# Third stage of a streaming encoder step: three weight products in fp32 on the weights as loaded, in place of three products of a hi/lo split

## The chip, the cores and the metric

The kernel runs on all 8 cores of one Trainium2 chip. Each core computes the same program on its own tokens: 64 rows of the prompt and the 16 rows of one sampled sequence, 80 rows together. The metric is device time in microseconds of the slowest core, the median over the runs. Engines are called as in the profile: PE (TensorE), DVE (VectorE), ACT (ScalarE), POOL (GpSimd), SP (SyncE, here a queue that issues DMAs).

## The reference, cut to what matters

```python
merged = sigmoid(ga) * (ya @ w_branch_fox) + sigmoid(gb) * (yb @ w_branch_band)
x = x + g1 * (merged @ w_out)
xf = _rmsnorm(x, norm_ffn) * (1 + sc2) + sh2
...
q = (xb @ w_query).reshape(PEER_BLOCK, PEER_HEADS, 2, PEER_HALF)
s = jnp.einsum('thcd,hcnd->thcn', q, sub_keys)
s1, i1 = lax.top_k(s[:, :, 0], PEER_TOPK)
s2, i2 = lax.top_k(s[:, :, 1], PEER_TOPK)
cand = (s1[..., :, None] + s2[..., None, :]).reshape(...)
top_s, top_c = lax.top_k(cand, PEER_TOPK)
```

All is float32 with a model width of 2048. The chosen 128 experts of each token (8 heads times 16) are then gathered and applied, which is the fourth stage.

## The kernel before, in words

The kernel has four stages, each a block of its own in the program, with a barrier between two. The first makes the adaLN rows and the normalised input, the second projects, attends and writes the gate rows to DRAM, the third is the one that the change touches (`third_stage`), the fourth (`expert_stage`) gathers two expert rows for each of 80 times 128 choices and is fed by indirect DMAs that POOL issues.

**The weight stream.** All weights come as tiles of 128x1024 fp32 (512 KB) in one order (`plan`, in `build`). SP issues their DMAs (`WeightStream.load`, L143) into a ring of 8 buffers, `weight_raw`. A tile is of a kind. A "whole" tile is read by PE from `weight_raw` (`next_whole`), and its buffer is free once PE has used it (`whole_used`). A tile of kind "dve" or "pool" is split: ACT rounds it to fp32r into `weight_hi` (`round`, L157), DVE or POOL subtracts to get `weight_lo` (`subtract`, L168), and `weight_raw` is free after the subtraction (`divided`). There are 3 pairs of hi and lo. PE takes such a tile with `next_split` and gives it back with `split_used`.

**The product.** `wide_product` and `wide_tile` (L406 to L408) compute 80x512 of output from one 128-row chunk of the left side and 128x512 of weights, two chunks a tile, with three fp32r matmuls each: x_hi by w_hi, x_hi by w_lo, x_lo by w_hi.

**The third stage before.** On PE in this order:
- branch product: 8 output blocks of 80x512, each from 4 tiles of `w_branch` (32 tiles, split by DVE), with the left side `y_hi`, `y_lo` made from `y_t` by ACT (L1035) and DVE (L1079). DVE multiplies each block by the sigmoid of its gate (L1088 to L1092) into `merged`. ACT makes the sigmoids (L1039) when the gate rows have come in.
- `merged` is transposed (L980) and split to `m_hi` and `m_lo` by DVE (`split_own`, L1067 and L1073).
- output product: 4 blocks from 8 tiles of `w_out` each (32 tiles, split by DVE), then gate, residual and norm (DVE L1102 to L1122, ACT L1045 and L1048), transpose and split again.
- query product: 4 blocks from 8 tiles of `w_peer_query` each (32 tiles, split by POOL). After each block DVE copies it to `q_rows` (L1188, which lies in `merged`), PE transposes it (L1003), DVE copies that to `q_t` (L1190), PE multiplies by the sub-keys (L1010), DVE copies the scores (L1192, into `gate_sigmoid`), and DVE picks the best (`retrieve`, L1140 to L1184).
- two late adaLN blocks, 16 whole tiles (L214), then the transposes of the expert numbers (L1019) and gates (L1023) and the end of the stage.

PSUM results go through two slots of two banks. `take_slot` lets PE write slot number u only when `out_read` shows that number u - 2 was read.

What sets the order around the change is this code, written out by hand for each engine; engines meet only by semaphores. The third stage's SP queue first issues the gate rows, the own rows, the adaLN rows, the norm gain (L961) and the sub-keys (L962), and then the weight tiles; 8 tiles of `w_branch` have been issued before the stage begins.

Of the kernel before, what the change touches and what calls it, by code (L numbers as in the profile page):

```python
# [915 lines left out]
def third_stage(c, inp, ws, ada, k, y_t, gate_rows, x_own, idx_t, gate_t, x_norm, ada_rows):  # L916

    nc = c.nc
    with ExitStack() as tmp:
        sb = lambda name, shape, dt=F32: c.sb(name, shape, dt, tmp)  # L920
        y_hi, y_lo = (sb(f"y_{n}", [P, 2, H, OWN], F32R) for n in ("hi", "lo"))
        m_hi, m_lo = (sb(f"mixed_{n}", [P, DC, OWN], F32R) for n in ("hi", "lo"))
# [24 lines left out]
        sem = {n: c.sem(f"third_{n}") for n in ("y_hi", "y_lo", "gated", "scaled", "x2", "squares", "root", "xn", "modulated", "split",  # L947
                                                  "shifted", "step", "exp", "found")}
        end = len(ws.plan)
        ada.late = ada_rows  # L950
        with nc.Block() as block:
# [14 lines left out]
            def _(pe):  # L966
                own = lambda buf: lambda i: buf[:, i, :]
# [20 lines left out]
                pe.wait_ge(sem["split"], 4)  # L988
                for n in range(NBLK):
                    a, _ = c.take_slot(pe)  # L990
                    wide_product(ws, pe, a[0:OWN, :], own(m_hi), own(m_lo), WIDE_TILES)

                turn_own(x_norm, sem["modulated"])
                pe.wait_ge(sem["split"], 8)
                pe.wait_ge(small_in, 48)
                for n in range(NBLK):
                    a, _ = c.take_slot(pe)
                    wide_product(ws, pe, a[0:OWN, :], own(m_hi), own(m_lo), WIDE_TILES)
# [12 lines left out]
                    mm.then_inc(c.out_ready, 1)  # L1011
                    c.count_fill()
# [15 lines left out]
            @block.gpsimd  # L1028
            def _(pool):
                ws.subtract(pool, "pool", end)  # L1030

            @block.scalar
            def _(act):
                at = ws.mix_from
                act.activation(y_hi[:], y_t[:], ACT.Copy).then_inc(sem["y_hi"], 1)  # L1035
                ws.round(act, at + SPLIT)
# [3 lines left out]
                at += 2 * NBLK * (H // KPT) + NBLK * WIDE_TILES  # L1040
                ws.round(act, at + SPLIT)
# [7 lines left out]
                for n in range(NBLK):  # L1049

                    ws.round(act, min(at + (n + 2) * WIDE_TILES + SPLIT, at + NBLK * WIDE_TILES))
                    act.wait_ge(sem["shifted"], n + 1)
                    act.activation(best[:, 2 * n:2 * n + 2], best[:, 2 * n:2 * n + 2], ACT.Exp).then_inc(sem["exp"], 1)

            @block.vector
            def _(dve):
                def read(op):
                    op.then_inc(c.out_read, 1)

                def split_own(first):  # L1060

                    for half in range(2):
                        slot = c.full_slot(dve)
                        for j in range(2):
                            at = slice(half * 8 + j * 4, half * 8 + j * 4 + 4)
                            src = slot[j][:, 0:4 * OWN].rearrange("p (i t) -> p i t", t=OWN)
                            op = dve.tensor_copy(m_hi[:, at, :], src)  # L1067
                        op.then_inc(sem["split"], 1)
                        dve.wait_ge(sem["split"], first + 2 * half + 1)
                        for j in range(2):  # L1070
                            at = slice(half * 8 + j * 4, half * 8 + j * 4 + 4)
                            src = slot[j][:, 0:4 * OWN].rearrange("p (i t) -> p i t", t=OWN)
                            op = dve.tensor_tensor(m_lo[:, at, :], src, m_hi[:, at, :].bitcast(F32), ALU.subtract)  # L1073
                        op.then_inc(sem["split"], 1)
                        dve.wait_ge(sem["split"], first + 2 * half + 2)
                        dve.sem_inc(c.out_read, 1)

                dve.wait_ge(sem["y_hi"], 1)
                dve.tensor_tensor(y_lo[:], y_t[:], y_hi[:].bitcast(F32), ALU.subtract).then_inc(sem["y_lo"], 1)  # L1079
                tiles = ws.mix_from  # L1080
                for g in range(2 * NBLK):
                    tiles += H // KPT
                    ws.subtract(dve, "dve", tiles + 1)
# [9 lines left out]
                split_own(0)  # L1093
                dve.wait_ge(small_in, 48)
                dve.wait_ge(ada_in, 16)
                for n in range(NBLK):

                    at = slice(n * WIDE, (n + 1) * WIDE)
                    tiles += WIDE_TILES
                    ws.subtract(dve, "dve", tiles + 1)  # L1100
# [23 lines left out]
                split_own(4)  # L1124
# [233 lines left out]
def build(nc, inp, proj, logf, y_out):  # L1358
    with ExitStack() as ctx:
# [25 lines left out]
        for array, kind in (("w_branch", "dve"), ("w_out", "dve"), ("w_peer_query", "pool")):  # L1385
            plan += [(kind, inp[array][i]) for i in range(inp[array].shape[0])]
# [141 lines left out]
```

## Time and profile before

| what | value |
|---|---|
| median of 3 runs | 1752.46 us (1751.91 to 1820.87) |
| span of the profiled execution, its slowest core | 1747.8 us |
| outside the span, against the median | 4.7 us |
| spans of the 8 cores | 1733.4 to 1747.8 us |
| mean granted clock of the two dies | 0.934 and 0.936 |
| PE busy | 1426.5 us, 82% |
| DVE busy | 684.8 us, 39% |
| ACT busy | 367.9 us, 21% |
| POOL busy | 415.2 us, 24% |

The profiled execution has only its span as a time of its own. The third stage runs from 938 to 1223 us on the slowest core. Busy time counts what an engine computes; issuing a DMA, waiting and branching are not in it. In a row of a timeline, the text in brackets at the end is the idle time before the instruction and what ended it.

### The profile page before, as it was taken

The numbers are of one execution on the slowest core, as the hardware profiler recorded it, in microseconds if no ns is written. First come the engines' busy times: TensorE is split into PE (matmuls) and PEld (weight loads), VectorE is DVE, ScalarE is ACT, GpSimd is POOL, SyncE is SP. The second block draws the span as 40 slices with busy tenths as digits, with TensorE's granted clock in tenths as the row PEclk, the third lists the DMA queues.
The fourth block names the chain that finished last, engine by engine and source line by source line (L and its number), as shares of the span: only waits on it lengthen the run. The fifth ranks groups of instructions, "written<-read, shape, count | busy, mean of one in ns | idle before, by whom it ended". The sixth has DMA issues, their size and how long they took to land. (4 is left out here: it accounts for less than half of the span.)

```text
span 1747.8 us, 17336 instructions; the slowest of 8 cores (1733.4 to 1747.8 us)
## 1 busy us (share of the span) xinstructions
PE 1426.5 (82%) x7204; PEld 871.2 (50%) x7204; DVE 684.8 (39%) x945; ACT 367.9 (21%) x447; POOL 415.2 (24%) x276
## 2 busy tenths in 40 slices
PE   2875899999999998799986786656666766999997
PEld 0323468777877877677763453332444443222221
DVE  0035640112233233222354688587677777000002
ACT  0104440102122222122243555420111111000001
POOL 0005022322222222222210002852432333323330
PEclk9997888889999999999998898878899999999999
DMA  9888667657766636755459987634999999999995
GB/s 299 299 293 265 204 193 222 211 183 241 220 244 209 200 111 205 240 210 170 168 174 277 334 265 255 192 98 155 296 340 332 344 337 337 343 334 342 333 344 193
DMA packets 105342, 437.45 MB, mean 250 GB/s; under 512 B 16184, under 2 KB 16448, under 8 KB 84416
## 3 DMA queue, kind: packets, MB, share of 16 engines
q1 hardware_dynamic: 72800, 260.14, 46.1%
q0 software_dynamic: 23040, 167.78, 28.2%
q10 hardware_dynamic: 9424, 8.42, 1.6%
q8 instruction: 57, 0.93, 0.2%
q14 instruction: 21, 0.17, 0.0%
HBM read 430.72 MB, written 5.57 MB: 250 GB/s over the span
## 5 line engine op out<-in xcount | busy, mean ns | idle before, releaser
L168 POOL TENSOR_TENSOR weight_lo<-weight_raw,weight_hi 128x1024 fp32r<-128x1024 f32 x98 | 243.3, 2500 | 785.2 <-ACT weight_hi L157 785.2
L157 ACT ACTIVATE weight_hi<-weight_raw 128x1024 fp32r<-128x1024 f32 x258 | 272.5, 1059 | 664.0 <-PE psum L408 203.0
L168 DVE TENSOR_TENSOR weight_lo<-weight_raw,weight_hi 128x1024 fp32r<-128x1024 f32 x160 | 217.8, 1382 | 95.1 <-ACT weight_hi L157 94.3
L1281 PE MATMUL psum<-expert_rows,group_weights 128*32 128x512 f32 x640 | 245.0, 598 | 7.4 <-DVE group_weights L1328 5.7
L421 PE MATMUL psum<-xm_hi,weight_hi 128*128 128x264 f32 x1056 | 225.1, 296 | 17.1 <-POOL weight_lo L168 15.2
L421 PE MATMUL psum<-xm_lo,weight_hi 128*128 128x264 f32 x1056 | 222.0, 293 | 0.0
L421 PE MATMUL psum<-xm_hi,weight_lo 128*128 128x264 f32 x1056 | 221.6, 293 | 0.0
L1317 DVE CUSTOM_DVE_ANT_0 expert_rows<-expert_rows,psum 128x2048 f32<-128x2048 f32 x80 | 183.0, 2288 | 66.3 <-DMA expert_rows<-in_expert_u,expert_index 64.6
L1271 PE MATMUL psum<-token_hi,pick_token 128*128 128x512 f32 x320 | 135.6, 424 | 85.7 <-DVE hidden L1317 76.7
L214 PE MATMUL psum<-weight_raw,const_cond 128*32 128x512 f32 x768 | 148.5, 661 | 55.0 <-DMA weight_raw<-in_w_ada 29.0
L421 PEld LDWEIGHTS psum<-xm_hi,weight_hi 128*128 128x128 f32 x1056 | 172.0, 199 | 28.7 <-issue 26.5
L421 PEld LDWEIGHTS psum<-xm_lo,weight_hi 128*128 128x128 f32 x1056 | 171.9, 198 | 0.0
L421 PEld LDWEIGHTS psum<-xm_hi,weight_lo 128*128 128x128 f32 x1056 | 171.5, 198 | 0.0
L1281 PEld LDWEIGHTS psum<-expert_rows,group_weights 128*32 128x32 f32 x640 | 63.3, 110 | 188.7 <-issue 151.1
L864 DVE COPY kv_new<-psum 128x16 f32<-128x16 f32 x32 | 5.6, 175 | 314.5 <-PE psum L421 314.5
L1272 PE MATMUL psum<-token_lo,pick_token 128*128 128x512 f32 x320 | 127.1, 397 | 0.0
L1271 PEld LDWEIGHTS psum<-token_hi,pick_token 128*128 128x128 f32 x320 | 60.8, 190 | 131.7 <-DVE hidden L1317 110.3
L1256 POOL DMA_INDIRECT expert_rows<-in_expert_v,expert_index x80 | 75.1, 939 | 174.9 <-PE psum L1281 158.2
L1256 POOL DMA_INDIRECT expert_rows<-in_expert_u,expert_index x80 | 76.6, 958 | 162.7 <-DVE hidden L1317 161.0
L214 PEld LDWEIGHTS psum<-weight_raw,const_cond 128*32 128x32 f32 x768 | 27.3, 116 | 157.1 <-DMA weight_raw<-in_w_ada 81.5
L406 PE MATMUL psum<-weight_hi,xm_hi 128*80 128x512 f32 x192 | 81.4, 424 | 24.3 <-DVE weight_lo L168 23.1
L1333 DVE COPY weight_raw<-psum 128x512 f32<-128x512 f32 x4 | 2.5, 684 | 246.9 <-PE psum L1281 246.9
(229 smaller groups left out, 1321.0 us busy)
## 6 DMA issues: line engine op xcount, KB each, us to landing
weight_raw<-in_w_ada SPq DMA_DIRECT2D x192, 512.0 KB, 8.4
weight_raw<-in_w_kv SPq DMA_DIRECT2D x64, 512.0 KB, 8.4
weight_raw<-in_w_gate SPq DMA_DIRECT2D x64, 512.0 KB, 7.1
weight_raw<-in_w_query_in SPq DMA_DIRECT2D x32, 512.0 KB, 5.4
weight_raw<-in_w_branch SPq DMA_DIRECT2D x32, 512.0 KB, 8.6
weight_raw<-in_w_out SPq DMA_DIRECT2D x32, 512.0 KB, 5.8
weight_raw<-in_w_peer_query SPq DMA_DIRECT2D x32, 512.0 KB, 4.4
x_features<-in_x_features SPq DMA_DIRECT2D x4, 1056.0 KB, 20.8
```

The source lines that it names most:

```text
L157: act.activation(self.hi[j % SPLIT][:], self.raw[:, n % RAW], ACT.Copy).then_inc(self.rounded, 1)
L168: eng.tensor_tensor(self.lo[j % SPLIT][:], self.raw[:, n % RAW], self.hi[j % SPLIT][:].bitcast(F32), ALU.subtract).then_inc(self.divided[w ...
L214: mm = pe.matmul(bank[q * QUAD:(q + 1) * QUAD, :], self.cond_act[:, chunk, :], w[:, kk * WIDE:(kk + 1) * WIDE], start=(chunk < 4), stop=(c ...
L406: pe.matmul(out, x_hi(chunk), w_hi[:, at], start=(chunk == 0), stop=False, skip_group_check=True)
L421: mm = pe.matmul(out[h][:, 0:HALF], w[:, at], x[:, chunk, h * HALF:(h + 1) * HALF], start=(chunk == 0 and j == 0), stop=(chunk == DC - 1 a ...
L864: dve.tensor_copy(new[:, r, m // 2, h, :], a[:, 0:TS])
L1256: pool.indirect_dma_start(out=rows[:, i % RING, :], out_offset=None, in_=table, in_offset=bass.IndirectOffsetOnAxis(ap=idx_t[:, t:t + 1], ...
L1271: pe.matmul(out, one, x_hi[:, at], start=True, stop=False)
L1272: mm = pe.matmul(out, one, x_lo[:, at], start=False, stop=True)
L1281: mm = pe.matmul(c.bank(n)[g * QUAD:(g + 1) * QUAD, :], wide_w[:, t, :], rows[:, i % RING, n * WIDE:(n + 1) * WIDE], start=(t < GROUPS), s ...
L1317: dve.tensor_tensor_reduce(out=rows[:, t % RING, :], in0=rows[:, t % RING, :], in1=c.bank(4 * (t % 2), 4), scale=1.0, scalar=0.0, op0=ALU. ...
L1333: dve.tensor_copy(sums[:, at], c.bank(n)).then_inc(copied, 1)
```

## The change

The tiles of `w_branch`, `w_out` and `w_peer_query` become whole tiles. A new function reads them from `weight_raw`, with the unsplit left side:

```diff
+def whole_product(ws, pe, out, x, tiles):
+    for i in range(tiles):
+        w = ws.next_whole(pe)
+        for kk in range(KPT):
+            chunk = i * KPT + kk
+            mm = pe.matmul(out, x(chunk), w[:, kk * WIDE:(kk + 1) * WIDE], start=(chunk == 0),
+                           stop=(chunk == tiles * KPT - 1), skip_group_check=True)
+        mm.then_inc(ws.whole_used, 1)
+    ws.c.full_at.append((ws.whole_used, ws.count[ws.at - 1] + 1))
...
-        for array, kind in (("w_branch", "dve"), ("w_out", "dve"), ("w_peer_query", "pool")):
-            plan += [(kind, inp[array][i]) for i in range(inp[array].shape[0])]
+        for array in ("w_branch", "w_out", "w_peer_query"):
+            plan += [("whole", inp[array][i]) for i in range(inp[array].shape[0])]
+            whole += inp[array].shape[0]
```

On PE the three products call it, and the waits for the splits go:

```diff
-                pe.wait_ge(sem["y_lo"], 1)
...
-                    wide_product(ws, pe, a[0:OWN, :], lambda i: y_hi[:, r, i, :], lambda i: y_lo[:, r, i, :], H // KPT)
+                    whole_product(ws, pe, a[0:OWN, :], lambda i: y_t[:, r, i, :], H // KPT)
...
-                pe.wait_ge(sem["split"], 4)
+                pe.wait_ge(c.out_read, c.filled)
```

ACT, DVE and POOL lose the rounding, the splits and the subtractions of this stage; POOL has nothing left in it. `split_own` becomes `keep_turned`, two copies for each half. ACT takes over the three copies for each query block, each waiting by its slot number (`query_slot`):

```diff
+                for n in range(NBLK):
+                    a = query_slot(act, n, 0)
+                    act.activation(q_rows[:, n % 2, :], a[0:OWN, :], ACT.Copy).then_inc(c.out_read, 1)
+                    a = query_slot(act, n, 1)
+                    act.activation(q_t[:, n % 2], a[:, 0:4 * OWN].rearrange("p (i t) -> p i t", t=OWN),
+                                   ACT.Copy).then_inc(c.out_read, 1)
+                    a = query_slot(act, n, 2)
+                    act.activation(score[:, 4 * n:4 * n + 4, :], a[0:OWN, :].rearrange("t (m k) -> t m k", k=NKEY),
+                                   ACT.Copy).then_inc(c.out_read, 1)
+                    if n:
+                        exp_best(n - 1)
+                exp_best(NBLK - 1)
...
                 for n in range(NBLK):
-                    a, _ = c.full_slot(dve)
-                    read(dve.tensor_copy(q_rows[:, n % 2, :], a[0:OWN, :]))
-                    a, _ = c.full_slot(dve)
-                    read(dve.tensor_copy(q_t[:, n % 2], a[:, 0:4 * OWN].rearrange("p (i t) -> p i t", t=OWN)))
-                    a, _ = c.full_slot(dve)
-                    read(dve.tensor_copy(score[:, 4 * n:4 * n + 4, :], a[0:OWN, :].rearrange("t (m k) -> t m k", k=NKEY)))
+                    c.emptied = first_query + 3 * (n + 1)
                     dve.wait_ge(c.out_read, c.emptied)
                     retrieve(n)
```

PE at the border between the first and the second query block, before. `merged` is the place of `q_rows`, `peer_q_t` that of `q_t`, `mixed` the transposed left side:

```order
L1003 MATMUL psum<-const_ident,merged 128x80 [waits out_read]
L1003 MATMUL psum<-const_ident,merged 128x80 x3
L1010 MATMUL psum<-sub_keys,peer_q_t 80x128 [waits out_read]
L1010 MATMUL psum<-sub_keys,peer_q_t 80x128 x3
L406 MATMUL psum<-weight_hi,mixed_hi 80x512 [waits weight_divided_pool,out_read]
L407 MATMUL psum<-weight_lo,mixed_hi 80x512
L408 MATMUL psum<-weight_hi,mixed_lo 80x512
```

The same place after the change:

```order
L1019 MATMUL psum<-const_ident,merged 128x80 [waits out_read]
L1019 MATMUL psum<-const_ident,merged 128x80 x3
L1026 MATMUL psum<-sub_keys,peer_q_t 80x128 [waits out_read]
L1026 MATMUL psum<-sub_keys,peer_q_t 80x128 x3
L418 MATMUL psum<-weight_raw,mixed 80x512 [waits weight_loaded2,out_read]
L418 MATMUL psum<-weight_raw,mixed 80x512
L418 MATMUL psum<-weight_raw,mixed 80x512 [waits weight_loaded3]
```

The order is the same; a tile is waited for as loaded and no longer as split by POOL, and a chunk is one matmul of the program in place of three.

DVE at the border between two retrievals, before:

```order
L1184 TENSOR_REDUCE found<-square 80x32
L1188 COPY merged<-psum 80x512
L1190 COPY peer_q_t<-psum 128x320
L1192 COPY gate_sigmoid<-psum 80x512
L1140 MAX top_keys<-gate_sigmoid 80x8 x4
```

The same place after, and then ACT from the root of the norm to the second exponential of the retrieval (`best` holds the chosen scores):

```order
L1187 TENSOR_REDUCE found<-square 80x32 [waits third_step]
L1143 MAX top_keys<-gate_sigmoid 80x8 [waits out_read,third_step]
L1143 MAX top_keys<-gate_sigmoid 80x8 x3
```

```order
L1055 ACTIVATE norm_cols<-norm_cols 80x1 [waits third_xn]
L1063 ACTIVATE merged<-psum 80x512 [waits weight_whole_used]
L1065 ACTIVATE peer_q_t<-psum 128x320 [waits out_ready]
L1068 ACTIVATE gate_sigmoid<-psum 80x512 [waits out_ready]
L1063 ACTIVATE merged<-psum 80x512 [waits weight_whole_used]
L1065 ACTIVATE peer_q_t<-psum 128x320 [waits out_ready]
L1068 ACTIVATE gate_sigmoid<-psum 80x512 [waits out_ready]
L1059 ACT_TABLE_LOAD
L1059 ACTIVATE best<-best 80x32 [waits third_shifted]
```

The three copies of a block have left DVE's row of work, and the copies of block n + 1 stand on ACT ahead of the exponential of block n.

## Rows read from the trace of the kernel before

**Rows 1.** Windows, core 2: stretch, length, busy of PE, PEld, DVE, ACT, POOL, clock, DMA share, GB/s
```profile
972.00:1016.00 44.00, 36.69 (x144) 21.72 (x144) 35.20 (x34) 27.55 (x26) 0.00 (x0) 0.91 0.98 339
1016.00:1090.00 74.00, 51.66 (x225) 32.35 (x224) 61.92 (x69) 38.93 (x43) 9.54 (x3) 0.88 0.78 259
1090.00:1197.00 107.00, 62.19 (x240) 36.55 (x240) 76.70 (x195) 32.66 (x33) 69.35 (x29) 0.85 0.47 143
```

**Rows 2.** Waits of 1090 to 1200 us: who waited for whom, total, times, longest
```profile
PE psum L1003 <- DVE merged L1188: 25.9, 4, 10.5
```

**Rows 3.** Timeline of PE, edges of the three products and of what follows
```profile
1022.32 0.71 PE L406 MATMUL psum<-weight_hi,mixed_hi 128*80 128x512 f32 x1 [3.31 <-DVE mixed_lo L1073]
...
1073.21 0.40 PE L408 MATMUL psum<-weight_hi,mixed_lo 128*80 128x512 f32 x1
...
1090.28 0.72 PE L406 MATMUL psum<-weight_hi,mixed_hi 128*80 128x512 f32 x1 [2.28 <-DVEq L1076]
...
1107.62 0.39 PE L408 MATMUL psum<-weight_hi,mixed_lo 128*80 128x512 f32 x1
...
1110.86 0.47 PE L406 MATMUL psum<-weight_hi,mixed_hi 128*80 128x512 f32 x1
...
1197.08 5.78 PE L214 MATMUL psum<-weight_raw,const_cond 128*32 128x512 f32 x32
...
1214.43 0.29 PE L1019 MATMUL psum<-const_ident,found 80*128 80x80 f32 x1
```

**Rows 4.** Timeline of PE, fp32r matmuls after a pause and some microseconds later
```profile
958.08 0.72 PE L406 MATMUL psum<-weight_hi,y_hi 128*80 128x512 f32 x1 [9.90 <-DVE weight_lo L168]
...
959.44 0.63 PE L406 MATMUL psum<-weight_hi,y_hi 128*80 128x512 f32 x1
959.87 0.63 PE L407 MATMUL psum<-weight_lo,y_hi 128*80 128x512 f32 x1
...
964.33 0.39 PE L406 MATMUL psum<-weight_hi,y_hi 128*80 128x512 f32 x1
964.56 0.39 PE L407 MATMUL psum<-weight_lo,y_hi 128*80 128x512 f32 x1
```

**Rows 5.** Source view of L1288: count, shortest, median, longest ns, first and last start
```profile
L1288 PE MATMUL psum<-weight_raw,const_ungroup x8: 592/592/657, 1732.3 to 1735.3; 128*80 128x512 f32 x8
```

**Rows 6.** Timelines of SP and ACT around the stage's first DMAs
```profile
950.32 50.02 SPq L143 DMA_DIRECT2D weight_raw<-in_w_branch  x24
```
```profile
972.06 1.06 ACT L157 ACTIVATE weight_hi<-weight_raw 128x1024 fp32r<-128x1024 f32 x1 [7.81 <-DMA weight_raw<-in_w_branch]
```

**Rows 7.** Source views of L1106, L1118 and L1154 on DVE, columns as in Rows 5
```profile
L1106 DVE SCALAR_TENSOR_TENSOR gain_rows<-ada_rows,gain_rows x1: 4441/4441/4441, 1075.0 to 1075.0; 80x2048 f32<-80x2048 f32 x1
```
```profile
L1118 DVE SCALAR_TENSOR_TENSOR x_norm<-x_own,norm_cols,gain_rows x4: 737/738/2030, 1080.1 to 1084.6; 80x512 f32<-80x512 f32 x4
```
```profile
L1154 DVE TENSOR_TENSOR square<-top_keys x4: 682/2915/2917, 1118.4 to 1203.2; 80x512 f32<-80x512 f32 x4
```

**Rows 8.** Timeline of DVE, edges of the first and the last retrieval
```profile
1111.86 0.87 DVE L1140 MAX8 top_keys<-gate_sigmoid 80x8 f32<-80x128 f32 x4
...
1137.30 0.69 DVE L1188 COPY merged<-psum 80x512 f32<-80x512 f32 x1
...
1197.91 0.87 DVE L1140 MAX8 top_keys<-gate_sigmoid 80x8 f32<-80x128 f32 x4
...
1213.05 0.29 DVE L1195 SCALAR_TENSOR_TENSOR found<-found 80x128 f32<-80x128 f32 x1
```

**Rows 9.** Timeline of DVE, transposed halves made into hi and lo ahead of the query product
```profile
1086.48 0.87 DVE L1067 CAST mixed_hi<-psum 128x320 fp32r<-128x320 f32 x2
1087.38 0.89 DVE L1073 TENSOR_TENSOR mixed_lo<-psum,mixed_hi 128x320 fp32r<-128x320 f32 x2
```

**Rows 10.** Windows as in Rows 1: dense matmuls in the second and in the fourth stage
```profile
230.00:380.00 150.00, 147.54 (x946) 114.85 (x945) 25.21 (x46) 26.05 (x26) 37.69 (x16) 0.81 0.67 209
1490.00:1740.00 250.00, 243.41 (x638) 63.06 (x634) 7.63 (x12) 2.84 (x8) 69.51 (x74) 1.00 0.94 321
```

More of the change, by code:

```diff
@@ L920, in third_stage @@
         sb = lambda name, shape, dt=F32: c.sb(name, shape, dt, tmp)
-        y_hi, y_lo = (sb(f"y_{n}", [P, 2, H, OWN], F32R) for n in ("hi", "lo"))
-        m_hi, m_lo = (sb(f"mixed_{n}", [P, DC, OWN], F32R) for n in ("hi", "lo"))
+        mixed = sb("mixed", [P, DC, OWN])
         merged = sb("merged", [OWN, D])
@@ L946, in third_stage, with query_slot @@
         small_in, gates_in, ada_in = c.sem("third_in"), c.sem("gates_in"), c.sem("ada_in")
-        sem = {n: c.sem(f"third_{n}") for n in ("y_hi", "y_lo", "gated", "scaled", "x2", "squares", "root", "xn", "modulated", "split",
-                                                  "shifted", "step", "exp", "found")}
+        sem = {n: c.sem(f"third_{n}") for n in ("gated", "scaled", "x2", "squares", "root", "xn", "modulated", "shifted", "step", "exp", "found")}
         end = len(ws.plan)
+        first_query = c.emptied + 2 * NBLK + 2 + NBLK + 2
+        def query_slot(eng, n, which):
+            u = first_query + 3 * n + which
+            eng.wait_ge(*c.full_at[u])
+            return c.slot(u)[0]
         ada.late = ada_rows
@@ L966, in _ @@
             def _(pe):
-                own = lambda buf: lambda i: buf[:, i, :]
-                pe.wait_ge(sem["y_lo"], 1)
                 for g in range(2 * NBLK):
@@ L987, in _ @@
                 turn_own(merged)
-                pe.wait_ge(sem["split"], 4)
+                pe.wait_ge(c.out_read, c.filled)
                 for n in range(NBLK):
                     a, _ = c.take_slot(pe)
-                    wide_product(ws, pe, a[0:OWN, :], own(m_hi), own(m_lo), WIDE_TILES)
+                    whole_product(ws, pe, a[0:OWN, :], lambda i: mixed[:, i, :], WIDE_TILES)
                 turn_own(x_norm, sem["modulated"])
-                pe.wait_ge(sem["split"], 8)
+                pe.wait_ge(c.out_read, c.filled)
                 pe.wait_ge(small_in, 48)
@@ L997, in _ @@
                     a, _ = c.take_slot(pe)
-                    wide_product(ws, pe, a[0:OWN, :], own(m_hi), own(m_lo), WIDE_TILES)
+                    whole_product(ws, pe, a[0:OWN, :], lambda i: mixed[:, i, :], WIDE_TILES)
                     filled = c.filled
@@ L1026, in _ @@
                     ada.turn(pe, n)
-            @block.gpsimd
-            def _(pool):
-                ws.subtract(pool, "pool", end)
             @block.scalar
             def _(act):
-                at = ws.mix_from
-                act.activation(y_hi[:], y_t[:], ACT.Copy).then_inc(sem["y_hi"], 1)
-                ws.round(act, at + SPLIT)
                 act.wait_ge(gates_in, 32)
@@ L1048, in _, with exp_best @@
                 act.activation(col[:, 1:2], col[:, 1:2], ACT.Sqrt).then_inc(sem["root"], 1)
-                for n in range(NBLK):
-                    ws.round(act, min(at + (n + 2) * WIDE_TILES + SPLIT, at + NBLK * WIDE_TILES))
+                def exp_best(n):
                     act.wait_ge(sem["shifted"], n + 1)
                     act.activation(best[:, 2 * n:2 * n + 2], best[:, 2 * n:2 * n + 2], ACT.Exp).then_inc(sem["exp"], 1)
+                for n in range(NBLK):
[10 more added lines that the diff above has]
+                exp_best(NBLK - 1)
             @block.vector
@@ L1058, in read, with keep_turned @@
                     op.then_inc(c.out_read, 1)
-                def split_own(first):
+                def keep_turned():
                     for half in range(2):
@@ L1065, in split_own @@
                             at = slice(half * 8 + j * 4, half * 8 + j * 4 + 4)
[L1066 to L1080, printed above, removed]
+                            op = dve.tensor_copy(mixed[:, at, :], slot[j][:, 0:4 * OWN].rearrange("p (i t) -> p i t", t=OWN))
+                        read(op)
                 for g in range(2 * NBLK):
-                    tiles += H // KPT
-                    ws.subtract(dve, "dve", tiles + 1)
                     r, at = g // NBLK, slice(g % NBLK * WIDE, (g % NBLK + 1) * WIDE)
@@ L1092, in _ @@
                         read(dve.tensor_tensor(merged[:, at], merged[:, at], part[:, g % 2], ALU.add))
-                split_own(0)
+                keep_turned()
                 dve.wait_ge(small_in, 48)
@@ L1123, in _ @@
                                           ALU.add).then_inc(sem["modulated"], 1)
-                split_own(4)
+                keep_turned()
                 done = [0]
```

4 lines of the change are left out of this document (removed).

## The prediction

> **What bounds the kernel now.** I read the page's slices first, to find the third stage (938 to 1223 us) and to see that the stage after it is fed by gathers, which the change does not touch. Then the windows of the stage [rows 1]. The reader is to see three regimes. From 972 to 1016 us (branch) the DMA engines are busy for 0.98 of the time at 339 GB/s. From 1016 to 1090 us (output product and norm) PE and DVE share the time. From 1090 to 1197 us (query product and retrieval) DMA falls to 0.47, PE is busy for 62.2 of 107 us, and DVE and POOL for 76.7 and 69.4. The table of waits says why [rows 2]: PE stood 25.9 us for the copy L1188, which is queued on DVE behind a retrieval. So in the query part the end is set by a chain on DVE, retrieval, copies, next retrieval, while PE has time to spare.
>
> The retrievals are themselves stretched. The first lasts from 1111.86 to 1137.30, 25.4 us, the last, of the same instructions, from 1197.91 to 1213.05, 15.1 us [rows 8]. POOL subtracts beside the first and not beside the last. A single row shows the same: L1154 takes 0.68 us once and 2.92 us in the middle of its four [rows 7].
>
> **The price of the new product.** A fp32r matmul of 512 columns starts 0.23 us after its neighbour at the high clock and 0.43 at the low one [rows 4]. A chunk has three, a tile of two chunks six: 1.38 us. For fp32 of the same shape (80 columns of the fixed side, 512 moving) there is one line: L1288, four matmuls of the program that the trace shows as 8, 1732.3 to 1735.3 us, thus 0.43 us apart [rows 5]. So a fp32 matmul is two instructions of 0.43 us, and a tile costs 4 x 0.43 = 1.72 us at the high clock, 3.44 at the low. PE gets 0.34 us more work a tile, 11 us for each product of 32 tiles. What the change takes away are the suppliers: on ACT, DVE and POOL everything that made weight_hi and weight_lo.
>
> **Branch (positions on core 2).** SP's queue does not change: the gate rows, x_own, adaLN rows, gain and keys stand ahead of tile 8, which is issued at 950.3 [rows 6] and landed at 972.06, where ACT's wait for it ended [rows 6]. PE finishes its first eight tiles earlier, but must wait for tile 8 as before, at a low clock. 24 tiles remain: 24 x 1.72 = 41.3 us, plus a start at the low clock. After such a pause PE began at 958.1, was still at the low distance at 959.9 and at the high one at 964.3 [rows 4], so the low clock lasted between 1.8 and 6.2 us; I take 5.2 us, of which half is lost, 2.6 (bounds 0.9 and 3.1). End: 972.1 + 41.3 + 2.6 = 1016.0. DMA delivers a tile in 512 KB / 339 GB/s = 1.55 us [rows 1], faster than PE asks, and the ring of 8 covers the landing time. The branch before ended at 1016.2. Gain 0.2 us: dearer matmuls use up what the missing splits give.
>
> **Turn of merged.** Each half had two casts (0.87 us) and two subtractions (0.89) [rows 9]; the second pair goes, so 1.8 us for two halves. The output product started at 1022.32 [rows 3] and now starts at 1022.3 - 0.2 - 1.8 = 1020.3.
>
> **Output product.** Before, 1022.3 to 1073.6 us, 51.3 us [rows 3]. Now 32 x 1.72 = 55.0, plus 2.6 for the low clock at its start and 0.2 until the last result is out: 57.8, end 1078.1. Loss 6.5 us here. PE no longer stops for DVE between blocks, since DVE has only the two operations of a block to do.
>
> **Norm.** Before, 16.7 us from 1073.6 to 1090.28 [rows 3]. POOL was already subtracting query tiles beside it. L1106 took 4.44 us; four times the 0.68 of an undisturbed 80x512 operation would be 2.7, and as one instruction it has its start only once, so I take 2.3, and 2.1 us go. One L1118 took 2.03 in place of 0.74, 1.3 us go [rows 7]. The subtractions of the split go again, 1.5 after a short wait for the second transposes. Together 4.9: 11.8 us, the query product starts at 1089.9, 0.4 us earlier than before.
>
> **Query product and retrieval.** A block is 8 x 1.72 = 13.8 us on PE. Between blocks PE waits for copy, transposes, copy, and runs the key products. With DVE idle that took from 1107.85 (the last matmul's 1107.62 and 0.23) to 1110.86, 3.0 us [rows 3]. ACT now does the copies. The trace has no PSUM copy of this shape on ACT; from below it is DVE's 0.69 us, from above the 1.06 us of L157 for twice the columns [rows 6], so at most 0.4 us a copy more. I take DVE's price, and keep 0.8 us a block, 3 us in all, as the upper end. Nothing of POOL runs now, so a retrieval costs the last one's 15.1 us, less than PE's period of 13.8 + 3.0 = 16.8. The bound changes from DVE to PE. Last block's matmuls end: 1089.9 + 4 x 13.8 + 3 x 3.0 + 2.6 = 1156.7; 3.0 us later, at 1159.7, PE begins the late adaLN tiles. ACT's exponential of block n stands behind three copies of block n + 1, but its result is wanted only at the end. These cost nothing.
>
> **Late adaLN tiles.** From 1197.08 to 1214.43 [rows 3] the 16 tiles took 17.3 us; eight are there, the other eight wait for buffers. This stays: 1159.7 + 17.3 = 1177.0. The last retrieval starts about 1.0 us after PE's next work, as 1111.86 stands to 1110.86, and ends at 1160.7 + 15.1 = 1175.8, in time. The transposes of the expert numbers, at 1214.43 before, come at 1177.0: **37.4 us earlier**. The rest of the stage and the 525 us from 1223 to the end move as they are; all cores have the same program and shift alike.
>
> **Sum.** Branch 0.2, turn 1.8, output -6.5, norm 4.9, query and retrieval 37.0 (107 us between the starts of query product and late tiles become 69.8). Total 37.4 us. Own span 1747.8 - 37.4 = 1710.4, plus the 4.7 us that the median of the runs has outside the span: **1715 us**, 2.1% less. That is just at the 2% (35 us) that a measurement of this kernel can tell from no change.
>
> **Rivals.**
> 1. *The clock is granted at 0.81 in the dense third stage.* For it: 230 to 380 us had 0.81 with PE busy for 147.5 of 150 us. Against it: 1490 to 1740 us, with PE busy for 243.4 of 250 us in fp32, had 1.00 [rows 10]. A tile would cost 1.72 / 0.81 = 2.12 us, 0.40 more, on the 88 tiles that are on the path: 35 us. Time 1750, no change. The Trainium skill (TensorE: Matmul & The Clock Gate, "Part 1: The HAM clock gate") states that with several cores of a die in dense matmuls a peak-current limit takes the die to 13/16 of the clock for as long as the load lasts. By that rule this rival is the likely one; the trace agrees in the first stretch and not in the second. Chance 0.10.
> 2. *The retrievals stay long,* because it is not POOL that stretches them. Then the first starts at 1110.3 (1089.9 + 13.8 + 2.6 + 4.0) and three of 25.4 and one of 15.1 us, with 0.3 between, end at 1202.5, 10.5 us before 1213.05. Time 1742. That L1154 takes 0.68 us in one retrieval and 2.92 in others [rows 7] speaks against it. Chance 0.05.
> 3. *Slower: PE runs the products at 1.2 GHz.* The pauses after each query block, and at each tile if PE catches up with the DMA, keep the clock at its low level. A tile then costs 3.44 us, each microsecond of high-clock work one more. With 88 tiles on the path that is 151 us less the 7.8 already counted: 1858. It reaches 1752.5 when 37 us of the 151 are lost, 75 us of PE time at 1.2 GHz beyond my 16. Against it: before, the 3.0 us pause at 1108 left the distance of the fp32r matmuls behind it at the high level. Chance 0.05 that more than 75 us are so lost.
> 4. *The change does not do what it says,* weights still wait on something. The order of instructions excludes it for the splits; what is left is that neighbouring fp32 matmuls don't follow each other at 0.43 us with new weights each time, since L1288 keeps one fixed side. Its price is open between 0.43 us and the full duration of one, 0.59 [rows 5], if nothing overlaps: up to 0.64 us a tile, 56 us, 1771. I take 0.43, since in the fp32r rows the fixed side also changes and the distance is that of the columns [rows 4]. Half of it (1743) is at the end of my range. Chance 0.05.
>
> **How the numbers follow.** My forecast has 0.75, with its own range of 1706 to 1728: earlier by less low clock, later by ACT's copies, more low-clock starts and small waits. A little over half of that lies below 1717.4, the 2% mark, so faster is 0.48. Rivals 1, 2, most of 4 and the rest of mine are within 2%: 0.46. Slower by over 2% (above 1787.5): rival 3 and a tail, 0.06. The range of 8 in 10 reaches up to rival 2 and half of rival 4: 1704 to 1742.
>
> **What would show it.** Right: L418 matmuls 0.43 us apart at the clock 1.0; the branch ending within 2 us of 1016; the output product 55 to 60 us long; all four retrievals near 15.1 us with L1157 (L1154 now) at 0.68; PE's waits on q_rows about 1 us each; late adaLN tiles starting near 1160. Wrong: distances of 0.53 (rival 1), 0.86 in the middle of blocks (rival 3), in between (rival 4), a retrieval of over 20 us (rival 2), or a stretch after the third stage that takes more than its 525 us because it starts at another moment.

## The result, and the profile after

The changed kernel took 1712.21 us in the median of 5 runs (1691.05 to 1809.75), the kernel before 1753.15 in the same comparison. The ratio is 0.971, with a 95% interval from 0.9624 to 0.9796: faster. The median lies in the forecast's range; the ratio puts the time at 0.971 x 1752.46 = 1702 us, 2 us under the range's lower end of 1704. The ratio leaves out runs that were disturbed by a die at a lower clock; 1691.05, 1711.19 and 1712.21 are left. The gap between the first and the other two needs a cause of its own.

Windows of the changed kernel on its slowest core, core 1 (columns as in Rows 1):

```profile
972.00:1016.00 44.00, 41.49 (x92) 14.48 (x93) 5.50 (x8) 0.00 (x0) 0.00 (x0) 0.92 0.96 331
1016.00:1090.00 74.00, 61.94 (x167) 23.28 (x166) 17.97 (x30) 4.38 (x10) 0.00 (x0) 0.94 0.74 251
1090.00:1160.00 70.00, 64.43 (x188) 24.51 (x190) 43.98 (x184) 8.24 (x16) 0.00 (x0) 0.96 0.72 238
```

Against [rows 1] the last line is the change. PE is busy for 64.4 of 70 us where it was for 62.2 of 107, DVE falls from 76.7 to 44.0 us, and POOL from 69.4 to nothing. The table of waits of 1085 to 1170 us:

```profile
DVE top_keys L1143 <- ACT gate_sigmoid L1068: 25.2, 4, 20.5
PE psum L1019 <- ACT merged L1063: 3.1, 4, 0.8
```

The 25.9 us in which PE waited for a copy behind a retrieval [rows 2] are 3.1. DVE now waits for PE's results, which reach it through ACT's copies: 20.5 of its 25.2 us are the wait for the first block, the other three are 1.6 each. The timeline of PE, core 1:

```profile
938.61 6.80 PE L418 MATMUL psum<-weight_raw,mixer_out 128*80 128x512 f32 x12 [1.71 <-PEq L558]
...
1022.23 1.94 PE L418 MATMUL psum<-weight_raw,mixed 128*80 128x512 f32 x4 [1.22 <-DVE mixed L1085]
...
1089.33 3.70 PE L418 MATMUL psum<-weight_raw,mixed 128*80 128x512 f32 x4 [0.98 <-DVE mixed L1085]
...
1108.93 3.60 PE L418 MATMUL psum<-weight_raw,mixed 128*80 128x512 f32 x8
...
1159.02 3.64 PE L214 MATMUL psum<-weight_raw,const_cond 128*32 128x512 f32 x32
...
1175.31 0.29 PE L1035 MATMUL psum<-const_ident,found 80*128 80x80 f32 x1 [0.16 <-DVE found L1193]
```

The transpose that stood at 1214.43 [rows 3] stands at 1175.31, after the same start of the stage at 938. Source views (columns as in Rows 5) give the prices:

```profile
L418 PE MATMUL psum<-weight_raw,mixed x256: 592/592/1139, 1022.2 to 1155.6; 128*80 128x512 f32 x128
```

```profile
L1063 ACT ACTIVATE merged<-psum x4: 593/593/594, 1106.2 to 1156.2; 80x512 f32<-80x512 f32 x4
```

```profile
L1109 DVE SCALAR_TENSOR_TENSOR gain_rows<-ada_rows,gain_rows x1: 2279/2279/2279, 1078.8 to 1078.8; 80x2048 f32<-80x2048 f32 x1
```

```profile
L1157 DVE TENSOR_TENSOR square<-top_keys x4: 679/682/682, 1115.1 to 1165.1; 80x512 f32<-80x512 f32 x4
```

128 matmuls of the program are 256 instructions. The DVE operation L1154 that took up to 2.9 us [rows 7] is L1157 now and takes 0.68 in all four retrievals. Each retrieval lasts 15.1 us, where the four of before lasted 25.4, 26.3, 19.5 and 15.1 on core 2. Last, the cores (span, mean granted clock), and the second stage's dense stretch on core 1 and then on core 7:

```profile
core 0: 1699.6 us, clock 0.950
core 1: 1709.2 us, clock 0.943
core 2: 1703.0 us, clock 0.946
core 3: 1696.6 us, clock 0.945
core 4: 1697.4 us, clock 0.947
core 5: 1704.7 us, clock 0.943
core 6: 1686.5 us, clock 0.965
core 7: 1684.5 us, clock 0.959
```

```profile
230.00:380.00 150.00, 147.54 (x947) 114.94 (x946) 24.98 (x46) 25.80 (x26) 37.69 (x16) 0.81 0.69 210
```

```profile
230.00:380.00 150.00, 149.13 (x1101) 119.99 (x1100) 23.95 (x47) 27.24 (x28) 42.58 (x18) 1.00 0.65 233
```

Cores 6 and 7 were not held at 0.81 as [rows 10] shows it of before. In 150 us core 7 did 1101 matmuls where core 1 did 947. It began the third stage at 911.7 and core 6 at 920.2, the other six at 930.7 to 938.3. In before's profile all eight cores have the stretch. A core of a profile is called *held* below if it has 0.81 in this window.

### The profile page after: what moved, and what is told of

It is laid out like the page before. It is cut to its first block and busy times, and to the rows that moved or that the text cites. A ratio compares the mean times of both kernels' runs of the same rounds, so it can differ in the third digit from the quotient of the medians.

```text
span 1709.2 us, 16650 instructions; the slowest of 8 cores (1684.5 to 1709.2 us)
## 1 busy us (share of the span) xinstructions
PE 1438.3 (84%) x7012; PEld 834.6 (49%) x7012; DVE 568.9 (33%) x860; ACT 272.3 (16%) x362; POOL 335.5 (20%) x244
## 5 line engine op out<-in xcount | busy, mean ns | idle before, releaser
L168 POOL TENSOR_TENSOR weight_lo<-weight_raw,weight_hi 128x1024 fp32r<-128x1024 f32 x66 | 163.9, 2493 | 551.6 <-ACT weight_hi L157 551.6
L157 ACT ACTIVATE weight_hi<-weight_raw 128x1024 fp32r<-128x1024 f32 x162 | 171.2, 1059 | 540.6 <-PE psum L433 172.1
L168 DVE TENSOR_TENSOR weight_lo<-weight_raw,weight_hi 128x1024 fp32r<-128x1024 f32 x96 | 142.8, 1504 | 60.2 <-ACT weight_hi L157 60.0
L418 PE MATMUL psum<-weight_raw,mixed 128*80 128x512 f32 x256 | 113.7, 605 | 2.2 <-DVE mixed L1085 2.2
```

What stands on the lines that cost most here:

```text
L157: act.activation(self.hi[j % SPLIT][:], self.raw[:, n % RAW], ACT.Copy).then_inc(self.rounded, 1)
L168: eng.tensor_tensor(self.lo[j % SPLIT][:], self.raw[:, n % RAW], self.hi[j % SPLIT][:].bitcast(F32), ALU.subtract).then_inc(self.divided[w ...
L418: mm = pe.matmul(out, x(chunk), w[:, kk * WIDE:(kk + 1) * WIDE], start=(chunk == 0), stop=(chunk == tiles * KPT - 1), skip_group_check=True)
```

## The experiments

The length of the third stage, from SP's issue of the gate rows to its issue of the final norm's gain, median over the cores of a profile, is 284.1 us before and 243.9 after. It is free of what happens in the second stage, so I compare by it as well as by the ratio. It is not free of a lower clock in the third stage itself, which three of the profiles below have on some cores (e3, e5, e11).

**e1, the query product alone.** Branch and output product keep their split; ACT makes the copies.

```diff
-        for array in ("w_branch", "w_out", "w_peer_query"):
-            plan += [("whole", inp[array][i]) for i in range(inp[array].shape[0])]
+        for array, kind in (("w_branch", "dve"), ("w_out", "dve"), ("w_peer_query", "whole")):
+            plan += [(kind, inp[array][i]) for i in range(inp[array].shape[0])]
```

> Branch and output product keep the hi/lo split of before (ACT and DVE as before), only the query product is fp32 on the weights as loaded, with ACT's copies. Theory A (the gain of the change is made between the end of the output product and the end of the retrievals, by POOL's subtractions and DVE's copies going): the output product is back at 51 us in place of 55 to 57, the turn of merged costs 1.8 us more, the rest is as in the changed kernel; the third stage takes 243 us against 248 in the changed kernel and 285 before, the time is about 41 us below before. Theory B (part of the gain comes from the branch and output products): third stage above 250 us, time less than 35 us below before.

Ratio 0.981 (0.9645 to 0.9974), third stage 240.9 us, 3 less than in the changed kernel: Theory A.

**e2, branch and output product alone.** The other half; query product, POOL and copies as before.

```diff
-        for array, kind in (("w_branch", "dve"), ("w_out", "dve"), ("w_peer_query", "pool")):
+        for array, kind in (("w_branch", "whole"), ("w_out", "whole"), ("w_peer_query", "pool")):
```

> Branch and output product in fp32 on the weights as loaded, query product split by POOL and copied by DVE as before. Theory A: branch end unchanged within 2 us, output product 5 us longer, turn 1.8 us shorter, so the third stage takes 288 us against 285 before; the time is 3 to 5 us above before, which is no change. Theory B: third stage below 280 us.

Ratio 0.9996 (0.9962 to 1.0031), third stage 284.0 us, as before. With e1: the whole gain is the query part's.

**e3, the copies alone.** All products split; ACT takes the three copies of a block between its roundings.

```diff
-                ws.round(act, min(at + (n + 2) * WIDE_TILES + SPLIT, at + NBLK * WIDE_TILES))
+                    ws.round(act, min(at + (n + 1) * WIDE_TILES + SPLIT, at + NBLK * WIDE_TILES))
+                    a = query_slot(act, n, 0)
+                    act.activation(q_rows[:, n % 2, :], a[0:OWN, :], ACT.Copy).then_inc(c.out_read, 1)
...
```

> All products split as before; only the three copies for each query block move from DVE to ACT. Theory A (POOL's subtractions stretch the retrievals): the retrievals beside them still take 25 us, but follow each other without a gap; POOL at 2.4 us a tile paces the blocks at 19 + 3 us, the stage ends some 18 us earlier. Rival (the retrievals are long because of DVE's own queue, the copies between them): all four take 15 us.

Ratio 0.9858 (0.9617 to 1.0099), which doesn't tell it from no change. The third stage is 275.2 us in the median, 9 us less than before, but the cores 0 to 3, 6 and 7 had a mean clock of 0.78 to 0.83 through their output product, cores 4 and 5 had 0.96 and 0.95. A stretch of it on core 7, and then on core 4:

```profile
1033.00:1078.00 45.00, 41.82 (x158) 26.26 (x157) 35.62 (x33) 27.84 (x27) 0.00 (x0) 0.81 0.94 293
```

```profile
1033.00:1078.00 45.00, 36.12 (x154) 21.92 (x152) 38.26 (x34) 31.91 (x36) 6.64 (x3) 0.99 0.98 327
```

Cores 4 and 5 took 267.1 and 264.6 us, 17 less than the same cores of before's profile (284.2 and 281.4), near the 18 expected. DVE's first operation of each retrieval, and L1173, the same operation as L1154 of before, core 7:

```profile
1120.85 0.87 DVE L1159 MAX8 top_keys<-gate_sigmoid 80x8 f32<-80x128 f32 x4 [23.25 <-ACT gate_sigmoid L1069]
...
1151.03 0.87 DVE L1159 MAX8 top_keys<-gate_sigmoid 80x8 f32<-80x128 f32 x4
...
1171.53 0.87 DVE L1159 MAX8 top_keys<-gate_sigmoid 80x8 f32<-80x128 f32 x4
...
1189.71 0.87 DVE L1159 MAX8 top_keys<-gate_sigmoid 80x8 f32<-80x128 f32 x4
```

```profile
L1173 DVE TENSOR_TENSOR square<-top_keys x4: 681/2901/2909, 1128.2 to 1195.0; 80x512 f32<-80x512 f32 x4
```

No idle time stands in brackets from the second on, and the distances are 30.2, 20.5 and 18.2 us (29.0, 21.9 and 16.0 on core 4): long retrievals beside POOL's work, back to back. The copies no longer hold the chain up, but DVE is still the bound.

**e4, fp32 alone.** The changed kernel with the three copies back on DVE.

```diff
-                    c.emptied = first_query + 3 * (n + 1)
+                    a, _ = c.full_slot(dve)
+                    read(dve.tensor_copy(q_rows[:, n % 2, :], a[0:OWN, :]))
...
```

> The changed kernel with the three copies of a query block back on DVE. Theory A: no subtraction stretches a retrieval, each takes 15.1 us; but a block's first copy waits for the retrieval before it, so a period is 15.1 + 3.9 = 19 us in place of 16.8: 7 us above the changed kernel over three blocks, 30 us below before. Rival (the copies' place on DVE was the main cost): more than 15 us above the changed kernel.

Ratio 0.9781 (0.9714 to 0.9847), third stage 253.4 us. Two successive blocks on core 4:

```profile
1109.97 0.87 DVE L1130 MAX8 top_keys<-gate_sigmoid 80x8 f32<-80x128 f32 x4
...
1125.12 0.69 DVE L1178 COPY merged<-psum 80x512 f32<-80x512 f32 x1
1126.46 0.49 DVE L1180 COPY peer_q_t<-psum 128x320 f32<-128x320 f32 x1 [0.65 <-PE psum L1019]
...
1129.25 0.87 DVE L1130 MAX8 top_keys<-gate_sigmoid 80x8 f32<-80x128 f32 x4
```

A retrieval of 15.1 us and 4.1 us of copies with their waits give a period of 19.3, over the 16.7 of the changed kernel. Of the 40.2 us, fp32 alone brings 30.7, and the copies alone 17 on the two cores of e3 that had the full clock. Together that would be 48: the two overlap, as each shortens the same chain on DVE. The copies cost 9.5 us here, where 7 were expected.

**e7 and e8, POOL's work put back.** The changed kernel, with one useless POOL operation for each query tile, released when PE has used the tile: a subtraction of 128x1024, or a memset that only writes (128x3072, of about the same duration). Neither touches the result.

```diff
+                for k in range(NBLK * WIDE_TILES):
+                    pool.wait_ge(ws.whole_used, base + k)
+                    pool.tensor_tensor(junk[:, 2, :], junk[:, 0, :], junk[:, 1, :], ALU.subtract).then_inc(junked, 1)
...
```

```diff
-                    pool.tensor_tensor(junk[:, 2, :], junk[:, 0, :], junk[:, 1, :], ALU.subtract).then_inc(junked, 1)
+                    pool.memset(junk[:, 0:3, :], 0.0).then_inc(junked, 1)
```

> The changed kernel with POOL subtracting one 128x1024 buffer from another for each of the 32 query tiles, a result that nothing uses. Theory A (POOL's subtractions stretch the retrievals): retrievals beside them take 25 us, the end of the stage is some 20 us later than in the changed kernel. Rival (the stretch came from DVE waiting on something else of the split): 15.1 us each and no change in time.

> As the kernel before it, but POOL writes 128x3072 zeros in place of each subtraction, so it is busy as long and reads nothing. If it is any work of POOL that stretches DVE's operations, the retrievals take 25 us again; if it is that POOL and DVE both read, they take 15 to 17 us and the time is that of the changed kernel.

Subtraction: ratio 0.9884 (0.9854 to 0.9914), third stage 265.0 us, three of four retrievals longer (25.3, 26.0, 16.5). Memset: 0.9848 (0.9785 to 0.991, from two runs), 253.2 us, all four longer (16.6 to 19.0 on core 2, 15.6 to 20.4 over all cores). So neither branch of e8's expectation came: writing alone gives back 9.3 us of the stage, less than half of the 21.1 of the subtractions. What of a retrieval was stretched (groups of DVE by line and shape: count, busy, mean ns), first beside the subtractions, core 1, then beside the memsets, core 2:

```profile
L1197 DVE TENSOR_TENSOR square<-square,top_keys_atf 80x512 f32<-80x512 f32 x8 | 13.6, 1705 | 0.3
...
L1199 DVE TENSOR_REDUCE found<-square 80x32 f32<-80x512 f32 x8 | 5.5, 682 | 0.3
L1190 DVE TENSOR_TENSOR best<-best,best_of_all 80x32 f32<-80x32 f32 x4 | 4.9, 1214 | 0.1
```

```profile
L1192 DVE CAST rank<-rank_at 80x64 f32<-80x64 uint32 x4 | 7.8, 1962 | 0.0
...
L1197 DVE TENSOR_TENSOR square<-square,top_keys_atf 80x512 f32<-80x512 f32 x8 | 5.5, 687 | 0.3
L1199 DVE TENSOR_REDUCE found<-square 80x32 f32<-80x512 f32 x8 | 5.5, 682 | 0.3
```

Without POOL, in the changed kernel, L1197's operation takes 0.69 us, L1190's 0.19 and L1192's 0.18. Subtractions hold up operations with two SBUF inputs, even one of 80x32 (1.21 us in the mean). Memsets leave the large product at 0.69 us and make a cast of 80x64 last 1.96 in the mean. The reduction is 0.68 us in both. Beside the subtractions of before both kinds are long (core 2; a cast of 80x64, then the 80x32 operation):

```profile
L1153 DVE CAST top_keys_atf<-top_keys_at 80x64 f32<-80x64 uint32 x4 | 6.1, 1525 | 0.1
...
L1175 DVE TENSOR_TENSOR best<-best,best_of_all 80x32 f32<-80x32 f32 x4 | 4.9, 1230 | 0.1
```

The Trainium skill (SBUF — State Buffer, "Who interferes with whom") says the like of a port pair that DVE and GpSimd lock for a whole instruction: two SBUF inputs contend with a GpSimd operation that reads SBUF, copies and casts can contend when they run in a mode that takes both port pairs, a reduction never does on this chip. The rows agree; in which mode the casts ran they don't tell.

**e5 and e9, the changed kernel again.** No edit; on two other occasions, beside e6 to e8 and beside e10 and e11.

> The changed kernel once more, to see what its runs differ by. Theory C (in the second stage a group of cores is granted 0.81 of the clock for some 162 us or not at all, in the kernel before as in the changed one, and it costs such a core 17 us): a run in which any core has the stretch takes 1711 us, a run with none 1691 us; the third stage is 244 us long in both. Rival (the change itself alters the second stage): the second stage of a core without the stretch differs in length from that of the like cores of the kernel before.

> The changed kernel once more, beside the two below. Theory A (the time of a run of this kernel is set by whether a core has the stretch of granted clock 0.81 in the second stage, worth 17 us; the third stage itself is 244 us): cores without it have spans of 1680 to 1702 us and a mean clock above 0.955, cores with it 1700 to 1712 and a mean clock of about 0.94; ratio 0.971 to 0.978. Rival B (the scatter has nothing to do with that clock): the spans of the cores do not follow their mean clocks.

e5: ratio 0.9756 (0.9714 to 0.9798). The three runs that it uses took 1702.99, 1703.68 and 1704.98 us with 0.956 or more on every core. Theory C had 1691 us for such a run, so it missed by 12 to 14 us. These runs were made on another chip than e9's, and before beside them took 1740.96 to 1747.53 in its 14 runs without a core under 0.942. What sets a chip's level stays open. The profile is of a run of 1766.10 us. In it cores 6 and 7 had the clock 0.81 from the late second stage (about 770 us) through the third. That stage took them 282.1 and 281.4 us, the other six 242.6 to 245.7. e9: ratio 0.973 (0.9671 to 0.9788). In its profile only cores 6 and 7 are held. Here is core 6, and then core 0:

```profile
230.00:380.00 150.00, 147.55 (x945) 114.85 (x944) 25.37 (x46) 26.19 (x26) 37.65 (x16) 0.81 0.66 206
```

```profile
230.00:380.00 150.00, 148.66 (x1088) 118.72 (x1089) 25.90 (x50) 26.46 (x26) 42.54 (x18) 1.00 0.70 237
```

Two of the five runs that e9's ratio uses have a mean clock of 0.959 or more on every core, and took 1694.39 and 1695.17 us. In each of the other three one pair of cores lies at 0.942 to 0.950, and they took 1708.19, 1709.96 and 1715.03. Core by core, those under 0.953 have a median span of 1705.1 us (6 cores), the others 1688.0 (34). Before, in its ten such runs beside e9, has the same two groups: 29 cores under 0.944 with 1747.6 us, 51 above with 1728.7. Its one run without a core of the first group took 1738.16 us, the others 1740.44 (one such pair) and 1751.46 to 1759.87. So a core is 17 to 19 us late at the lower level, in either kernel, and one pair of eight cores mostly suffices to set the time. Rival B of e9, that the spans don't follow the clocks, is out. The run of 1691.05 us is one without such a pair (0.957 to 0.965 on all cores), as the 1694.39 and 1695.17 of e9 are.

**e6, 16 more branch tiles ahead of the small loads.** Eight are issued before the stage; with this line tiles 8 to 23 go ahead of the small loads and the last eight stay behind them.

```diff
+                ws.load(sp, ws.mix_from + 24)
                 sp.dma_start(x_own[:], inp["x_own"]).then_inc(small_in, 16)
```

> The changed kernel, with SP issuing the own rows, adaLN rows, norm gain and sub-keys after the first 24 branch tiles in place of ahead of tile 8. Theory D (the branch product's end is set by tile 8, which lands behind those rows at 972, and PE stands idle some 20 us for it): the branch ends 10 to 16 us after less, the time is 10 to 16 us below the changed kernel. Rival (DMA bandwidth in the stretch is the limit whatever the order): less than 5 us.

Ratio 0.9782 (0.9738 to 0.9827), the same as e5 within the intervals. The third stage is 239.1 us, 5 less than on the six cores of e5. PE's longest wait for a branch tile is 14.5 us on core 7 of e6. On core 6 of e9 it is longer:

```profile
PE psum L418 <- DMA weight_raw<-in_w_branch: 22.1, 1, 22.1
```

It is not the same tile. PE on core 7 of e6:

```profile
924.26 42.97 PE L418 MATMUL psum<-weight_raw,mixer_out 128*80 128x512 f32 x96 [4.14 <-PEq L558]
981.76 8.47 PE L418 MATMUL psum<-weight_raw,mixer_out 128*80 128x512 f32 x15 [14.53 <-DMA weight_raw<-in_w_branch]
```

96 instructions are 24 tiles: the small loads have moved from ahead of tile 8 to ahead of tile 24, and the wait with them. The branch is 4 to 5 us shorter (73 us in place of 78). The loads pass in the same stretch, where the DMA share is 0.99 or more on this core, and Theory D's 10 to 16 us were out of reach: its rival, less than 5 us, holds. The ratio hides the gain, as three of e6's six runs have a pair of cores under 0.951 (1710.54 to 1719.89 us) and none of e5's three has. Its other three took 1696.91, 1699.47 and 1701.94 us, 4.5 less in the mean than e5's 1702.99 to 1704.98, about what the stage lost. That is 0.3% from three runs each: likely, not shown beyond doubt.

**e10 and e11, candidates.** e10 is e1 again, e11 is e1 with e6's line (16 tiles moved, not the 24 that its expectation says).

> Branch and output product split as before, query product in fp32, copies on ScalarE. Theory A (the branch part is bound by DMA in either form and the output product's 4 us more are given back by the norm, so the whole gain is the query part's): the same as the changed kernel within 0.4%, third stage 241 us against 244. Rival B (the fp32 branch and output product bring something of their own, since the first look at this kernel gave 0.981 with an interval from 0.965 to 0.997): slower than the changed kernel by 0.5 to 1%.

> The same with the 24 remaining branch tiles issued ahead of the own rows, adaLN rows, norm gain and sub-keys. Theory A (in the stage's start DMA bandwidth binds, and the small loads only change places): third stage 236 to 240 us, time within 0.3% of the kernel without this edit. Rival B (the split branch is behind in the order of its splits and gains more from early tiles than the fp32 branch did): third stage 228 to 234, 0.5% faster.

e10: ratio 0.9766 (0.9714 to 0.9818), third stage 241.5 us; e9, beside it, had 0.973 and 244.0. So the fp32 branch and output product cost some 2.5 us of the stage, but no difference in time can be measured. e11: 0.9818 (0.9772 to 0.9865), third stage 248.2, of which cores 0 and 1 (274 and 267) had 0.81; the other six had 245.5 to 248.9. Both theories of e11 fell. Ahead of the split branch the early tiles do harm: ACT's longest wait for a branch tile, core 2, is 16.8 us where e10 has 7.5. As in e6 it is another tile. In e10 ACT waits for tile 8, which SP issues at 933.4 us; ACT is ready for it at 947.5 and starts on it at 955.1. In e11 it waits for tile 24, which SP issues at 966.3, behind the small loads; ACT is ready at 970.1 and starts at 986.9. The branch ends 84.1 us into the stage where e10 has 78.3 (medians). No version beats the changed kernel by its ratio; e6 is the only one that may, by the 4.5 us above.

## Why the prediction was right and where it was wrong

On the profiled core the positions came out as follows (predicted, measured):

| step | predicted | measured |
|---|---|---|
| branch ends | 1016.0 | 1018.2 |
| output product | 1020.3, 57.8 us long | 1022.2, 55.2 |
| norm | 11.8 us | 11.9 |
| query product starts | 1089.9 | 1089.3 |
| late adaLN starts | 1159.7 | 1159.0 |
| expert numbers transposed | 1177.0 | 1175.3 |
| span | 1710.4 | 1709.2 |

That the last line is so near is partly luck. The branch came out 2.2 us later and the output product 2.6 shorter, and core 1 has a long third stage, 247.5 us. On the median core the stage shrank by 40.2 us and not by the 37.4 of the sum: the output product went from 51.1 to 56.0 us (4.9 more and not 6.5), and from the start of the query product to the late tiles it was 68.5 in place of 106.7 (38.2 less and not 37.0).

*Query product and retrieval*, 37 us of the sum: right in size and mechanism. It is shown by e1 and e2 (the gain is there and nowhere else), e7 and e8 (POOL's work stretches DVE, 21 us when subtractions are put back and 9 for memsets) and e3 with e4 (both POOL and the place of the copies count). The 21.1 us of e7 and the 9.5 of e4 make 31 of the 40.2; what makes up the rest no run shows by itself. Rival 2 is out: without POOL all retrievals are short. Its price counted the third retrieval at 25.4 us, where before had 19.5.

*Branch*: the cause, the wait for tile 8, was right. It landed at 974.4 on this core and not at 972.1, which is the 2.2 us. *Output product*: 2.6 us for a low clock at its start were too much. It took 32 x 1.72 us plus 0.2 here and 1.8 more on four cores (0, 2, 3 and 5), which did start at the low clock. Core 0's first six instructions take 4.50 us, where core 1's first four, above, take 1.94:

```profile
1012.70 4.50 PE L418 MATMUL psum<-weight_raw,mixed 128*80 128x512 f32 x6 [1.22 <-DVE mixed L1085]
```

*Copies*: ACT needs 0.59 us for 80x512 from PSUM, less than DVE's 0.69 that I took, and far from my upper bound.

*Rival 1* was the one with something in it. The changed third stage did not run at 0.81 in the profile shown. In e5 it did on one pair of cores, and cost 38 us there, near the 35 that I worked out. In e11 it did on cores 0 and 1, which took 26 and 18 us more than the others, and in e3 on six cores, both with the output product split. The Trainium skill (TensorE: Matmul & The Clock Gate, "Part 1: The HAM clock gate") puts this limit on a whole die for as long as the load lasts. Here it came and went by pairs of cores; on core 2 of before it ended at 388 us though PE was busy for all of the 42 us behind it, and the dense fp32 stretch of the fourth stage [rows 10] had 1.00. Rivals 3 and 4 are out: eight L418 instructions take 3.60 us, that is seven distances of 0.43 us and the 0.59 of the last.

**What failed** are two steps, both in the frame around the third stage.

1. *"plus the 4.7 us that the median of the runs has outside the span".* In the 111 runs of both kernels and the experiments whose core spans are known, the time is 1.8 to 3.2 us over the slowest span, and 1.8 or 1.9 in all those of before. The 4.7 was a difference between two executions, profiled and median one. With 1.8, the same sum gives 1712.2; the profiled run had 1711.19 and the median 1712.21.
2. *"The rest of the stage and the 525 us from 1223 to the end move as they are; all cores have the same program and shift alike"*, with the third stage's start at 938 us taken as fixed. It isn't: it is 912 and 920 on the two cores of the changed kernel's profile that are not held, and 912 to 921 on the six of e9's, in a program that is the same up to there. The profile of before could show only one level, as all its cores were held. The run of 1691.05 us had mean clocks of 0.957 to 0.965 on all cores. It is 20 us below the level that the sum describes, and it pulled the ratio down to 0.971; without it the other two give 0.9767 (1711.7 / 1752.5). My range went down by 11 us only, for "less low clock" in the third stage. Level against level the change is worth 41 us with held cores (1752.5 to 1711.7), and 43 without (1738.2, a single run, to 1694.8, beside e9). Beside e5 it is 41 (1744.9 to 1703.7, medians of the runs without a core at the lower mean clock).

Of the 13 us between the forecast's 1715 and the ratio's 1702, the first step is 2.9. The rest is the second: without the run of 1691.05 the ratio's time would be 0.9767 x 1752.46 = 1711.6 us. Lowered by the 2.9 us alone, the range would have begun at 1701 and just held the 1702.

What stays open: what lets a pair of cores be held in one run and not in the next, and whether the changed kernel is held less often. By mean clocks it was in e9 (6 of 40 cores against 29 of 80), but e11, with the same second stage, has 22 of 40 cores under 0.948, some by its third stage.

## What to carry to other kernels

When DVE is the bound and POOL works beside it, look at the same DVE instruction with and without POOL before counting instructions: here a dearer matmul (1.72 us a tile for 1.38) paid, since it took POOL's work from beside DVE's and let a retrieval shrink from as much as 26.3 us to 15.1. Compare every core's granted clock and span in one profile; if all cores sit at one level, a range has to leave room for the other level, though the change doesn't touch that stage. Do the same for the stage that you measure: in e3 the median over the cores said 9 us and the two cores at the full clock said 17. And take the time outside the span from runs whose spans are known, not from the median less the span of another run.

## What the runs showed of the hardware that I had not expected

- In the second stage, pairs of cores (0 and 1, 2 and 3, ...) were granted 0.81 from about 225 to 388 us, or 1.00, with the same program. It costs such a core 17 to 19 us. The stretch can lie elsewhere: on core 2 of e8 it was from about 385 to 545 us, on core 1 of e7 from about 695 to 855.
- A 128x3072 memset of 2.66 us on POOL holds up casts and small copies of DVE (a cast of 80x64 from 0.18 us to a mean of 1.96), but left the two-input products of 80x512 in L1195 and L1197 at 0.69.
- ACT copies 80x512 fp32 from PSUM in 0.59 us, DVE in 0.69.
- The length of the output product fell into two groups over the cores, 55.2 and 56.9 us, with the same instructions. In the longer ones instructions near the start stand 0.85 us apart in place of 0.43: TensorE was at the lower of its two levels, 1.2 GHz, there and not in the shorter ones, after the same 4 us between the end of the branch product and this one. Why it fell on some cores only stays open.
